# Folding the sparse expert sums and the next norm's squares and sums into the end of the v stage, with a fused last norm stored in four pieces

### Which function is being tuned?

```python
def rmsnorm(x, w):
    xf = x.astype(jnp.float32)
    y = xf * lax.rsqrt(jnp.mean(xf * xf, axis=-1, keepdims=True) + EPS)
    return (y * w.astype(jnp.float32)).astype(x.dtype)
...
        for i in range(DEPTH):
            ...
            hn = rmsnorm(x, norm_mix[i]) * (1 + sc1) + sh1
            ...                      # even_mixer in layer 0, ssd_mixer in layer 1
            x = x + g1 * m
            hn = rmsnorm(x, norm_ffn[i]) * (1 + sc2) + sh2
            x = x + g2 * peer(hn, peer_w_q[i], peer_keys[i], peer_u[i], peer_v[i])
        return rmsnorm(x, norm_final), finals_f, finals_b
...
def peer(h, w_q, sub_keys, u_tab, v_tab):      # 8 heads, top 16 of 16384 experts each
    ...
        act = jax.nn.gelu(jnp.einsum("tkd,td->tk", u, xt), approximate=False)
        return jnp.einsum("tk,tkd->td", gt * act, v)
```

### What does the change do?

The two half sums of the 64 sparse sample tokens are no longer transposed and added by VectorE in two more passes. Two products with the halves of the identity matrix accumulate them, transposed and added, into columns 448 to 511 of each chunk's bank, which the dense part leaves free. VectorE then adds 512 columns at once. ScalarE squares each chunk into `squares` (the memory of the gathered rows) as soon as it is drained, and TensorE sums them in the same block, into two banks (`x_sums`) that live on into the next block. The prompt's accumulator is transposed between the third and the fourth of these sums. The norm that follows begins at its square root. In the last norm one VectorE instruction a chunk applies the reciprocal root and the weight, in place of VectorE and then two ScalarE instructions, and the output goes out in four DMAs of two chunks. In the scan, the banks of `x_sums` take the place of `p_t` and `p_seg`.

```diff
 # class NormFront (used by norm_and_dt with summed_already=True)
             def squares(self, act):
+                if self.summed_already:
+                    act.sem_inc(squared, NCH)
+                    return
...
             def sums(self, pe):
+                if self.summed_already:
+                    pe.sem_inc(summed, NCH)
+                    return
...
 # values
-                outs = [pb(f"ov{tag}{d}", into=ph) for d in range(NCH)]
+                outs = x_sums + [pb(f"ov{tag}{d}", into=ph) for d in range(2, NCH)]
+                squares = own_rows
...
                         pe.wait_ge(jobs_done, len(ALL_JOBS))
-                        for t in range(SPARSE_TILES):
-                            for c in range(NCH):
-                                bank = 2 * t + c // 4
-                                if c % 4 == 0:
-                                    pe.wait_ge(drained, bank + 1)
-                                ins = nc.tensor.transpose(outs[bank][:, (c % 4) * P:(c % 4 + 1) * P],
-                                                          units.accs[t][:, c * P:(c + 1) * P], masks[:, IDENT, :])
-                                if c % 4 == 3:
-                                    ins.then_inc(turned, 1)
+                        for c in range(NCH):
+                            for h in range(2):
+                                last = nc.tensor.matmul(outs[c][:, DENSE:SAMPLE], lhsT=units.accs[1][:, c * P:(c + 1) * P],
+                                                        rhs=masks[:, IDENT, h * HALF:(h + 1) * HALF], start=h == 0, stop=h == 1)
+                            last.then_inc(folded, 1)
+                        for c in range(NCH):
+                            pe.wait_ge(squared, c + 1)
+                            nc.tensor.matmul(x_sums[0][:, :], lhsT=masks[:, ONES, :], rhs=squares[:, c, 0:SAMPLE],
+                                             start=c == 0, stop=c == NCH - 1)
+                            if c == 2:
+                                pe.wait_ge(drained, 4)
+                                for k in range(NCH):
+                                    ins = nc.tensor.transpose(outs[2 + k // 4][:, (k % 4) * P:(k % 4 + 1) * P],
+                                                              units.accs[0][:, k * P:(k + 1) * P], masks[:, IDENT, :])
+                                    if k % 4 == 3:
+                                        ins.then_inc(turned, 1)
+                        for c in range(NCH):
+                            pe.wait_ge(squared, NCH + c + 1)
+                            nc.tensor.matmul(x_sums[1][:, 0:PROMPT], lhsT=masks[:, ONES, :], rhs=squares[:, c, SAMPLE:TOK],
+                                             start=c == 0, stop=c == NCH - 1)
 # ScalarE
+                        act.wait_ge(jobs_done, len(ALL_JOBS))
+                        for c in range(NCH):
+                            act.wait_ge(drained, c + 1)
+                            nc.scalar.activation(squares[:, c, 0:SAMPLE], xT[:, c, 0:SAMPLE], ACT.Square).then_inc(squared, 1)
+                        for c in range(NCH):
+                            act.wait_ge(drained, NCH + c + 1)
+                            nc.scalar.activation(squares[:, c, SAMPLE:TOK], xT[:, c, SAMPLE:TOK], ACT.Square).then_inc(squared, 1)
 # VectorE
                         for d in range(NCH):
-                            dve.wait_ge(v_done, N)
-                            x = xT[:, d, 0:DENSE]
-                            v.scalar_tensor_tensor(x, in0=outs[d][:, 0:DENSE], scalar=mods[:, G2 * NCH + d, 0:1], in1=x,
+                            dve.wait_ge(folded, d + 1)
+                            x = xT[:, d, 0:SAMPLE]
+                            v.scalar_tensor_tensor(x, in0=outs[d][:, 0:SAMPLE], scalar=mods[:, G2 * NCH + d, 0:1], in1=x,
                                                    op0=ALU.mult, op1=ALU.add).then_inc(drained, 1)
...
                         for c in range(NCH):
                             dve.wait_ge(turned, c // 4 + 1)
-                            add_turned(0, c, slice(SAMPLE, TOK), slice(0, P))
-                        for c in range(NCH):
-                            dve.wait_ge(turned, 2 + c // 4 + 1)
-                            add_turned(1, c, slice(DENSE, SAMPLE), slice(0, HALF)).then_inc(first_half, 1)
-                        for c in range(NCH):
-                            dve.wait_ge(first_half, c + 1)
-                            add_turned(1, c, slice(DENSE, SAMPLE), slice(HALF, P))
+                            x = xT[:, c, SAMPLE:TOK]
+                            v.scalar_tensor_tensor(x, in0=outs[2 + c // 4][:, (c % 4) * P:(c % 4 + 1) * P],
+                                                   scalar=mods[:, G2 * NCH + c, 1:2], in1=x,
+                                                   op0=ALU.mult, op1=ALU.add).then_inc(drained, 1)
...
+        def last_norm():
+            with sums_life.pop(), ExitStack() as ph:
...
+                    def _(act):
+                        nc.scalar.activation(rms[:, 0:SAMPLE], x_sums[0][:, :], ACT.Sqrt, bias=eps[:, :],
+                                             scale=1.0 / D_MODEL).then_inc(rooted, 1)
+                        nc.scalar.activation(rms[:, SAMPLE:TOK], x_sums[1][:, 0:PROMPT], ACT.Sqrt, bias=eps[:, :],
+                                             scale=1.0 / D_MODEL).then_inc(rooted, 1)
...
+                    def _(dve):
+                        dve.wait_ge(rooted, rooted_before + 2)
+                        dve_steps.did(nc.vector.reciprocal(rms[:, :], rms[:, :]))
+                        dve_steps.settle(dve)
+                        for c in range(NCH):
+                            nc.vector.scalar_tensor_tensor(out[:, c, :], in0=xT[:, c, :], scalar=col("norm_final", c, c + 1),
+                                                           in1=rms[:, :], op0=ALU.mult, op1=ALU.mult).then_inc(scaled, 1)
...
+                    def _(sp):
+                        for q in range(NCH // 2):
+                            sp.wait_ge(scaled, scaled_before + 2 * q + 2)
+                            sp.dma_start(y_out[:, 2 * q:2 * q + 2, :], out[:, 2 * q:2 * q + 2, :]).then_inc(stored, 16)
+                        sp.wait_ge(stored, 16 * NCH // 2)
...
-        yT_out = sb("yT_out", [P, NCH, TOK])
-        norm_modulate("last", yT_out, lambda c, k: col("norm_final", c, c + 1), None)
-        stored = sem("stored")
-        with nc.Block() as block:
-            @block.sync
-            def _(sp):
-                sp.dma_start(y_out, yT_out[:, :, :]).then_inc(stored, 16)
-                sp.wait_ge(stored, 16)
+        last_norm()
```

More of the change, by code:

```diff
@@ L280, in hybrid_trunk @@
         x_parked, x_back = sem("x_parked"), sem("x_back")
[L282 to L292, removed]
-                with nc.Block() as block:
-                    @block.scalar
-                    def _(act):
-                        for c in range(NCH):
[L297 to L304, removed]
-                        for c in range(NCH):
[L306 to L313, removed]
-                        for c in range(NCH):
[L315 to L327, removed]
@@ L338, in hybrid_trunk, with __init__ @@
             side_in = None
-            def __init__(self, temps, h2, scale, shift, by_token=None, in_psum=None, dense_copies=()):
+            def __init__(self, temps, h2, scale, shift, by_token=None, in_psum=None, dense_copies=(), summed_already=False):
+                self.summed_already = summed_already
                 self.in_psum, self.dense_copies = in_psum, dense_copies
@@ L936, in peer_sem @@
             return peer_sems[name]
+        x_sums, sums_life = [], []
         STAGE_JOBS = unit_jobs()
@@ L993, in peer @@
                     scatter_gates(layer, tag, h2, idT, units, factors)
+                sums_life.append(ExitStack())
+                x_sums[:] = [pb(f"x_sums{tag}{k}", into=sums_life[-1]) for k in range(2)]
                 values(layer, tag, units, factors)
@@ L1517, in values @@
                 assert rows_in.jobs.index(("add", DOTTED[1])) >= jobs_at[WEIGH_AT + 1][0]
-                outs = [pb(f"ov{tag}{d}", into=ph) for d in range(NCH)]
+                outs = x_sums + [pb(f"ov{tag}{d}", into=ph) for d in range(2, NCH)]
                 by_piece = lambda ap: ap.rearrange("p (w t) -> p w t", t=PIECE)
-                (whi_done, mul_done, ahi_done, alo_done, v_done, drained, first_half, turned) = (
-                    peer_sem("v_" + n) for n in ("whi_done", "mul_done", "ahi_done", "alo_done", "v_done", "drained",
-                                                 "first_half", "turned"))
+                (whi_done, mul_done, ahi_done, alo_done, v_done, folded, drained, turned, squared) = (
+                    peer_sem("v_" + n) for n in ("whi_done", "mul_done", "ahi_done", "alo_done", "v_done", "folded", "drained",
+                                                 "turned", "squared"))
+                squares = own_rows
```

(26 more changed lines are left out.)

### Where does the old version spend its time?

How to read it: one execution, slowest core, us unless ns; L and a number is a source line. 1 busy time by engine, 2 the same in 40 slices (tenths; PEclk the granted TensorE clock), 3 DMA queues, 4 the chain that set the end, 5 groups by cost and what they waited for, 6 DMA issues and landing times. The chain is left out here.

```text
span 4333.1 us, 61084 instructions
## 1 busy us (share of the span) xinstructions
PE 4039.1 (93%) x22164; PEld 3726.4 (86%) x22164; DVE 3321.6 (77%) x6160; ACT 1684.2 (39%) x3051; POOL 1910.5 (44%) x1108
## 2 busy tenths in 40 slices
PE   7989999999999999969889789899999999999997
PEld 7879899899988999858788669799998998898885
DVE  5967699799967878857787545348997997887886
ACT  3231333477732323334344222323336775332322
POOL 1213476655544545501122223236775553554552
PEclk9999999999999999988898899999999999999998
DMA  6543477899999999910101314226779999999994
GB/s 228 196 169 139 150 269 258 289 367 365 360 324 358 362 370 366 324 44 34 59 36 58 115 58 146 83 96 229 261 255 340 366 367 338 346 376 383 346 341 164
DMA packets 401300, 1054.50 MB, mean 243 GB/s; under 512 B 23792, under 2 KB 201200, under 8 KB 396272
## 3 DMA queue, kind: packets, MB, share of 16 engines
q1 hardware_dynamic: 289136, 645.76, 41.6%
q0 software_dynamic: 112000, 406.90, 25.5%
HBM read 923.46 MB, written 128.45 MB: 243 GB/s over the span
## 5 line engine op out<-in xcount | busy, mean ns | idle before, releaser
L1554 PE MATMUL ov_p<-acts_p,wide_v_p 128*128 128x448 f32 x6144 | 1268.3, 368 | 36.4 <-DVE acts_p L1625 25.9
L1554 PEld LDWEIGHTS ov_p<-acts_p,wide_v_p 128*128 128x128 f32 x6144 | 1160.4, 189 | 143.9 <-DVE acts_p L1625 32.5
L525 PE MATMUL he_p<-h_p,wide_early_p 128*128 128x448 f32 x3456 | 709.7, 366 | 1.1 <-POOL wide_early_p L1076 1.1
L525 PEld LDWEIGHTS he_p<-h_p,wide_early_p 128*128 128x128 f32 x3456 | 647.7, 188 | 57.4 <-issue 2.2
L525 PE MATMUL hl_p<-h_p,wide_late_p 128*128 128x448 f32 x2688 | 576.5, 370 | 15.6 <-DVE wide_late_p L1470 15.6
L525 PEld LDWEIGHTS hl_p<-h_p,wide_late_p 128*128 128x128 f32 x2688 | 499.9, 189 | 53.5 <-issue 16.0
L1595 ACT ACTIVATE acts_p<-hidden_in_p 128x448 fp32r<-128x448 f32 x256 | 148.1, 579 | 837.5 <-DVE hidden_in_p L1621 837.2
L1076 POOL TENSOR_TENSOR wide_early_p<-ring,wide_early_p 128x1024 fp32r<-128x1024 f32 x144 | 363.3, 2523 | 247.9 <-ACT wide_early_p L1138 246.0
L1327 DVE SCALAR_TENSOR_TENSOR acc_p<-rows_v_p,weight_p,acc_p 128x1024 f32<-128x1024 f32 x262 | 335.4, 1280 | 5.7
L1138 ACT ACTIVATE wide_early_p<-ring 128x1024 fp32r<-128x1024 f32 x144 | 152.7, 1061 | 478.7 <-PE he_p L525 449.4
L1309 POOL DMA_INDIRECT rows_v_p<-in_v,ids_p x136 | 233.4, 1716 | 226.0 <-DVE acc_p L1327 182.3
(11 more groups left out here) (331 smaller groups left out, 6816.6 us busy)
## 6 DMA issues: line engine op xcount, KB each, us to landing
ring<-in_stream SPq DMA_DIRECT2D x162, 2048.0 KB, 10.7
hidden_in_p<-hidden SPq DMA_DIRECT2D x64, 896.0 KB, 16.6
gbuf_p<-gates SPq DMA_DIRECT2D x64, 832.0 KB, 12.2
hidden<-gelu_early_p SPq DMA_DIRECT2D x144, 224.0 KB, 2.9
gates<-staged_p SPq DMA_DIRECT2D x14, 2048.0 KB, 8.3
hidden<-gelu_late_p SPq DMA_DIRECT2D x112, 224.0 KB, 4.7
gates<-kept_p SPq DMA_DIRECT2D x12, 2048.0 KB, 8.0
ada_ineven_in<-in_ada_rows SPq DMA_DIRECT2D x16, 1024.0 KB, 5.0
```

The source lines that it names most:

```text
L525: last = nc.tensor.matmul(out, lhsT=w, rhs=rhs[:, c, part, cols_], start=start and n == 0, stop=stop and n == 2)
L1554: last = nc.tensor.matmul(outs[d][:, 0:DENSE], lhsT=wide[:, s, w_part, d * P:(d + 1) * P], rhs=acts[:, s, a_part, :], start=begin, stop=end)
```

### What were the times without the change?

| | |
|---|---|
| median of 3 runs (lowest to highest) | 4339.8 us (4337.26 to 4343.44) |
| the profiled execution: its own time, its span | 4334.7 us, 4333.1 us |
| mean granted clock of TensorE, share of full speed | 0.965 |
| busy share of the span: TensorE, VectorE, GpSimd, ScalarE | 93%, 77%, 44%, 39% |
| products of the v stage (L1554), both layers, busy | 1268.3 us in 6144 instructions |

### What happened to the run time?

Change in run time: -0.56%.

The changed kernel takes 4315.55 us (median of five runs, 4308.13 to 4321.18) against 4339.8 us before. The ratio is 0.9944 with a 95% interval of 0.9931 to 0.9958, which is 18 to 30 us less. The profiled execution took 4320.55 us, with a span of 4318.9 us, and is one of the longer ones of the changed kernel.

What follows compares the result with a forecast made beforehand. The prediction took TensorE to bound the new stretch, 13.8 us after the last v product. Savings of 7.2 us in layer 1, 7.0 in layer 0 and 5.6 at the end sum to 19.8, giving 4320 us, range 4312 to 4328.

Steps and rivals of the forecast that it cites:

- a sum of 19.8 us: Whole kernel: 7.2 us saved in layer 1, 7.0 in layer 0 and 5.6 at the last norm and store.
- premise that nothing overlaps: Old stretch, last v product to reciprocal: each step waits for the one before; 23.65 us in layer 1, 23.45 in layer 0.
- TensorE bound the new stretch: After the last v product: TensorE's work takes 13.8 us, drain and squares hide under it, reciprocal starts at 16.4.
- The fold: End of the v stage: added work of 32 instructions of 64 columns, estimated at 0.12 us each, 3.8 us.
- The exposed table load: Behind the block's end: the square root's table load, 1.28 us, formerly hidden behind sums, now stands exposed.
- The last quarter: Span's end: the last store carries a quarter of the bytes and takes 3.9 us instead of 7.8.
- The fused pass: Last norm: about 0.8 us a chunk, 6.5 in all; last store issued at 10.9 instead of 12.64.
- All three terms: Savings claimed: 7.2 us in layer 1, 7.0 in layer 0, 5.6 in the last norm and store.
- The way to the other side: Whole span: lower clock grants in three more fortieths, some 10 us each, ending near 4350 us; slower given 0.01.

### Why was the prediction right?

The forecast was 4320 us, from a sum of 19.8 us; measured are 4315.55 us, 24 us less (18 to 30 by the interval). The main cause is that the end of the v stage and the norm behind it, a chain in which VectorE, ScalarE and TensorE largely waited for one another, became three overlapping passes over the chunks. From the last product to the reciprocal it is 15.7 us instead of 23.55 in layer 0 and 15.6 instead of 23.75 in layer 1, and from the last reciprocal to the end 14.0 instead of 20.5. Together that is 22.4 us, inside the interval. The forecast's premise that nothing overlaps in the old stretch was too strong: the three engines were busy 32 us in 23.6.

**What binds.** The prediction had TensorE bound the new stretch, with drain and squares hidden under the fold, the sums, the transposes and the prompt's sums, 13.8 us. The last sum ended at 13.1 us in both layers, and TensorE was busy for all of them. The fold (the products that add the two half sums into the banks) was put at 3.8 us for 32 instructions, from float32 instructions of 96 columns at 0.14 us; measured are 0.12 us each, and the sums start 3.4 us after the last product.

**The exposed table load.** The forecast was that the 1.28 us load for the square root, covered by sums before, would stand in the open behind the block's end. It does: it starts about 0.3 us after the last sum, and the roots and VectorE's reciprocal wait behind it in both layers. The Trainium skill, "ScalarE: Activation LUTs", section "What ACT_TABLE_LOAD costs", gives about 1283 ns for the load, which the trace has, and 1380 ns for a drain on top. No such drain stands behind the load here: the load ended at 4303.90 and the root began at 4303.92.

**The store.** The last quarter was put at 3.9 us from issue to end instead of 7.8; it took 3.3 (4315.57 to 4318.9). The fused pass was put at 6.5 us and took 6.46. With the single store put back alone, this stretch grew by 4.55 us, so the pieces give that much and the fusion 1.72 us, close to the 3.9 and 1.7 of the sum. The Trainium skill, "DMA: Bandwidth & Descriptors", section "Anatomy of one DMA — SWDGE (gpsimd) path", fits a transfer issued from GpSimd as about 2.0 us plus bytes over 436 GB/s; an estimate from it is 8.0 us for the whole output and 3.5 for a quarter. Measured for these stores, which SyncE issues, are 7.5 and 3.0, so the slope holds here and the fixed part is half a microsecond smaller.

**What was mis-sized.** All three terms came out 0.85 to 0.9 us too small: 7.0 us for layer 0 measured 7.85, 7.2 us for layer 1 measured 8.1, and 5.6 us for the end measured 6.5. In each layer 0.7 us of it is TensorE's work, put at 13.8 us and measured at 13.1, mostly the fold (the sums start at 3.4 us, not 3.8); another 0.1 is that the old stretch was counted from VectorE's first addition and not from the end of the last product. At the end, 0.6 us is the last store, which had been put at half of the whole one without a working, and 0.2 its issue, 10.67 us after the reciprocal began and not 10.9.

**What the prediction did not see.** It counted the fold only as work that the change adds, and the early sums and the dropped VectorE additions as what pays. The runs show that neither the fold nor the early sums pay much without the other. With the sums put back behind the v stage and the fold kept, a layer gains only 1.0 to 3.2 us; with the fold undone and the early sums kept, 1.6 to 2.1 us; with both, 7.9 to 8.1. A square can start only when all 512 sample columns of its chunk are final. With the fold that is after one VectorE instruction, and the first square starts 1.35 us behind the last product. With the old additions put back in their place, VectorE first drains all eight chunks and adds eight halves, and the first square starts at 6.8 us. TensorE then waits, and the clock falls too: of the 5.8 and 6.5 us that this loses, 1.7 and 2.5 are the first three sums, which ran slower, in stretches with a mean granted clock of 0.83 and 0.77.

**What came out by luck.** The prediction priced every sum at TensorE's full clock without asking whether it would have it. Before, TensorE stood idle for 7.9 us ahead of the norm, its first sums ran at the lower of its two levels (1.2 GHz; two instructions took 2.07 us instead of 1.02), and the mean granted clock of the stretch was 0.78. After, it goes from the fold straight to the sums and the clock is 1.00. That part was tested alone, with unused products that kept TensorE busy in the kernel before. Four of them brought 2.45 us in layer 0, where the clock then was 1.00, and 0.97 us in layer 1, where it was 0.93. With seven, which held the norm up by 2.9 and 1.2 us, the stretch from the first square to the reciprocal ran at 1.00 in both layers and took 10.75 us instead of 13.21 and 13.41. So of the 7.9 and 8.1 us a layer some 2.5 can come with the clock, and most comes from the shorter, overlapping chain.

**The way to the other side** was a lower clock elsewhere. It did not come: the mean over the span is 0.965 before and after. Over eight traces the time outside the three stretches varied between 4263.7 and 4276.3 us, with kernels that share this code at either end, so no part of the gain or loss can be placed there. What makes it vary was not tried.

### What carries over to other kernels?

At the seam between two stages, ask what makes an element final. Moving the next stage's reduction forward pays only if the last correction of that element also moves forward; here either half alone gave 1 to 3 us a layer and both gave 8. A store at the very end can be worth cutting into pieces, here 4.55 us: the last piece is issued no earlier, but only its own bytes are left to land. Where the whole program scatters by more than the change is worth (26 runs of the kernel before lay between 4326 and 4361 us), compare the touched stretches in the traces, which repeat to a tenth of a microsecond.

### What did the runs show of the hardware?

Four unused products ahead of the old norm did not hold TensorE's clock alike in the two layers of one execution: with the same 2.45 us without a product ahead of the first sum, it ran two instructions in 1.13 us in layer 0 and, in layer 1, in 1.86. With seven, and 1.06 us without a product, it was 1.12 and 1.13. In the changed kernel, whose TensorE goes on without such a wait, both layers agreed to 0.06 us.
